# 38 v rows of the first block go through TensorE, and u rows of the third block are taken while it is routed

## The chip, the cores and the metric

The kernel runs on one core of one Trainium2 chip. The metric is device time in microseconds (us), from the start to the end of one execution. The parts of the core that matter here are TensorE (matrix products into PSUM), VectorE and ScalarE (elementwise work), GpSimd (here it only issues gathers), SyncE (it issues the plain loads) and the 16 DMA engines that move the data.

## The reference

One inference step of a hybrid decoder layer, for 512 prompt tokens and 32 sample tokens of width 2048. A token mixer (attention and a linear recurrence) comes first. The change is in what follows it, the PEER part, cut here to its core:

```
q = (xt @ p['peer_wq']).reshape(t, PEER_HEADS, 2, PEER_HALF)     # 8 heads
s1 = einsum('thd,nd->thn', q[:, :, 0], p['peer_k1'])            # 128 keys each
s2 = einsum('thd,nd->thn', q[:, :, 1], p['peer_k2'])
v1, i1 = top_k(s1, 16);  v2, i2 = top_k(s2, 16)
cand = v1[..., :, None] + v2[..., None, :];  best, sel = top_k(cand, 16)
eid  = (i1 * N_KEYS + i2)[sel]                                  # 128 experts of 16384 per token
gate = softmax(best)
u = p['peer_u'][eid]
act = gelu(einsum('tkd,td->tk', u, xt))
coef = gate * act
return einsum('tk,tkd->td', coef, p['peer_v'][eid])
```

All of it is float32. Each token picks 128 experts; each expert has a row of 2048 numbers in the u table and one in the v table.

## The kernel before

The tokens are five blocks: 0 to 3 with 128 tokens each, and 4 with the 32 sample tokens (spread over 128 partitions, four experts side by side, so it has 32 columns). Blocks 0 and 1 are worked first (`g` = 0), blocks 2, 3 and 4 after them (`g` = 1).

*Columns.* One "column" is expert j of all tokens of one block: a gather brings 128 rows of 2048 numbers (1 MB) into a slot, one row for each partition. `COLS` lists all 832 columns in one order, and GpSimd (`fetch_rows`, gather at L231) and VectorE (`use_rows`) go through them in it. A u column is multiplied with the tokens and summed (L242), a v column is scaled with the token's coefficient and added to the block's sum (L248). The first `RING_END` columns go round six slots; after that there are five (`RING2`), since the sixth becomes a buffer for v chunks. A slot is fetched again when its last column has been used. The u columns of block 2 and later wait in fours of heads: 16 columns for each routed head (`s_route`).

*Two ways to the v sum.* Blocks 0, 3 and 4 take their v rows as columns. Blocks 1 and 2 (`DENSE`) go through TensorE: the coefficients are spread over all 16384 experts ("spreading", `build`, L1705), and the whole v table is streamed in 128 chunks of 1 MB and multiplied ("products", L1719). There are two halves of 64 chunks. Spreading goes in batches of four tokens: VectorE makes `hot1` (L1845, L1848), ScalarE `hot2` (absolute differences at L1606, one-hot at L1612), TensorE multiplies, ScalarE empties the bank (`keep`, L1618).

*Order of stage 9*, the last stage, with times of the trace before. Its engines run four separate programs that meet at semaphores:
1. Block 2 to 4 are routed, from 2421 us: TensorE makes queries (L1674) and scores for each of eight heads, VectorE finds the keys and experts of block 2 head by head, with v columns of block 0 in between (8 ahead, then 4 for each head, 2 at the end).
2. First spreading for block 1 (batches 0 to 31), four u columns of block 2 with each, from 2616 us; then for block 2 (batches 32 to 63).
3. First products, from 3021 us, while VectorE takes 112 u columns of block 3 and routes blocks 3 and 4. ScalarE then copies both sums (L1638).
4. Second spreading (batches 64 to 127), from 3469 us, with 48 u columns of blocks 3 and 4.
5. Second products, from 3674 us, while VectorE takes 160 v columns of blocks 4 and 3; the norms and stores end the kernel.

Of the kernel before, what the change touches and what calls it, by code (L numbers as in the profile page):

```python
# [14 lines left out]
P = 128  # L15
# [57 lines left out]
class Steps:  # L73
# [10 lines left out]
    def settle(self):  # L84
# [9 lines left out]
SEGS = ((0, 0, 0, 128), (0, 1, 0, 128), (1, 0, 0, 128), (0, 2, 0, 128), (0, 3, 0, 128), (0, 4, 0, 32),  # L94
        (1, 4, 0, 32), (1, 3, 0, 128))
COLS = [(table, tb, j0 + j) for table, tb, j0, n in SEGS for j in range(n)]
N_COLS = len(COLS)
RING_END = 384


def build_trunk(nc, io):
    with ExitStack() as ctx:
# [101 lines left out]
        s_route = sem("late_heads_routed")  # L204
# [9 lines left out]

        def end_of(table, tb):

            return max(c for c in range(N_COLS) if COLS[c][:2] == (table, tb)) + 1

# [4 lines left out]
        def fetch_rows(g_, upto):  # L223
            for c in range(fetched[0], min(upto, N_COLS)):
                table, tb, j = COLS[c]
                if LAST[c] is not None:
                    g_.wait_ge(s_used, LAST[c] + 1)
# [7 lines left out]

        def use_rows(v, upto):
            for c in range(used[0], upto):
                table, tb, j = COLS[c]
                row, act = ring[SLOT[c]], slot_col(acts0, acts1, tb, j)
                v.wait_ge(s_row[SLOT[c]], 16 * NTH[c])  # L240
                if table == 0:
                    v.tensor_tensor_reduce(row, row, Xn[(0, 1, 0, 0, 1)[tb]], 1.0, 0.0, ALU.mult, ALU.add,  # L242
                                           act).then_inc(s_used, 1)
                else:
                    dst = (h0[:, 0], None, None, h1[:, 1], Xn[0])[tb]
                    if c:
                        v.wait_ge(s_used, c)
                    v.scalar_tensor_tensor(dst, row, act, dst, ALU.mult, ALU.add).then_inc(s_used, 1)  # L248
                used[0] = c + 1

        def use_some(v, n):
            use_rows(v, used[0] + n)
# [8 lines left out]
        def gelu(act, tb):  # L261
            act.wait_ge(s_used, end_of(0, tb))
# [252 lines left out]
        def stage1(g, columns):  # L515
# [4 lines left out]
            with block_() as block:  # L520
# [78 lines left out]
                def _(g_):  # L599
                    if columns:  # L600
                        fetch_rows(g_, used[0] + sum(columns) + RING)
# [80 lines left out]
        def stage2(g, columns):  # L682
# [6 lines left out]
            with block_() as block:  # L689
# [27 lines left out]
                def _(g_):  # L717
                    if columns:
                        fetch_rows(g_, used[0] + RING)
# [79 lines left out]
        def stage3(g, columns):  # L799
# [6 lines left out]
            with block_() as block:  # L806
                @block.gpsimd
                def _(g_):
                    if g:
                        load_cache(g_, 0)  # L810
                        fetch_rows(g_, used[0] + columns * len(its) + RING)
# [125 lines left out]
        def stage4(keys_cols, values_cols):  # L937
# [5 lines left out]
            with block_() as block:  # L943
                @block.gpsimd
                def _(g_):
                    for i in range(1, 32):
# [12 lines left out]
                        fetch_rows(g_, ahead + RING)  # L959
# [128 lines left out]
        def stage5(g, columns):  # L1088
# [8 lines left out]
            with block_() as block:  # L1097
# [18 lines left out]
                def _(g_):  # L1116
                    if columns:
                        fetch_rows(g_, used[0] + columns * NCH + RING)
# [69 lines left out]
        def stage6(g, columns):  # L1188
# [3 lines left out]
            with block_() as block:  # L1192
# [12 lines left out]
                def _(g_):  # L1205
                    if columns:
                        fetch_rows(g_, used[0] + columns * NCH + RING)
# [33 lines left out]
        kkT = at(46368, 2 * NK, "p (a n) -> p a n", a=2)  # L1241
# [5 lines left out]
        def stage7(g, columns):  # L1247
# [7 lines left out]
            with block_() as block:  # L1255
# [6 lines left out]
                def _(act):  # L1262
                    squares(act)
                    act.wait_ge(s_kkt, g + 1)
                    act.activation(kkT, PS[:, 4, 0:2 * NK].rearrange("p (a n) -> p a n", a=2), ACT.Copy).then_inc(s_kke, 1)
# [3 lines left out]
                def _(g_):  # L1269
                    if columns:  # L1270
                        fetch_rows(g_, used[0] + columns + RING)
# [25 lines left out]
        def stage8():  # L1297
# [30 lines left out]
            with block_() as block:  # L1328
# [11 lines left out]
                def _(pe):  # L1340
# [10 lines left out]
                    def scores(c):  # L1351
# [3 lines left out]
                        for i, tb in enumerate(tbs):  # L1355
                            for u in range(2):
                                ins = pe.matmul(key_scores(c, i, u)[0:rows(tb)], qc[:, c % 2, u, i * P:i * P + rows(tb)],
                                                kkT[:, u, :], start=True, stop=True)
# [114 lines left out]
        vrows = [at(o, D) for o in (45472, 47520, RING2 * D)]  # L1473
        iota = const[:, C_IOTA:C_IOTA + NK]
# [27 lines left out]
        s_score3, s_g2s, s_g2b = sem("late_scores_sbuf"), sem("gain_for_samples"), sem("gain_for_block_3")  # L1502
        s_logits, s_exps = sem("late_gate_logits"), sem("late_gate_exp")

        def stage9():
# [22 lines left out]
            def root(act, n):  # L1528
# [5 lines left out]
                else:  # L1534
                    if tb in DENSE:
                        act.wait_ge(s_summed, 4)
                    else:
                        act.wait_ge(s_used, end_of(1, tb))
# [8 lines left out]
            with block_() as block:  # L1547
                @block.sync
                def _(sp_):
# [12 lines left out]
                    sp_.wait_ge(s_used, end_of(0, 2))  # L1562
                    sp_.dma_start(Xn[0], io["norm2_g"][0].partition_broadcast(P)).then_inc(s_g2b, 16)
                    for n in range(3, NK):
# [5 lines left out]
                        if n == NK - 4:  # L1570
                            sp_.wait_ge(s_used, end_of(0, 4))
# [12 lines left out]
                def _(act):  # L1584
# [11 lines left out]
                    def by_slot(b):  # L1596
                        act.wait_ge(s_cutT, b + 1)
                        act.activation(lists[:, :, P * b:P * (b + 1)], PS[:, 4, 0:3 * P].rearrange("p (a t) -> p a t", a=3),
# [16 lines left out]
                    def keep(k, t):  # L1615
                        act.wait_ge(s_spread, k + 1)
                        for a in range(2):
                            ins = act.activation(spread[a][:, :, t:t + 4],  # L1618
                                                 PS[:, k % 4, 0:4 * NH1].rearrange("p (t i) -> p i t", t=4)[:, 32 * a:32 * a + 32],
                                                 ACT.Copy)  # L1620
                        ins.then_inc(s_kept, 1)

                    def build(half, blocks):
# [3 lines left out]
                        for k, t in todo:  # L1627
                            if by_scalar(k):
# [38 lines left out]
                def _(pe):  # L1667
# [10 lines left out]
                    def scores(c):  # L1678
# [5 lines left out]
                        for u in range(2):  # L1684
                            pe.matmul(scores_at(c, 0)[:, u], qc1[:, c % 2, u, 0:P], kkT[:, u, :], start=True, stop=True)
                            pe.matmul(scores_at(c, 1)[:, u], qc1[:, c % 2, u, P:2 * P], kkT[:, u, :], start=True, stop=True)
                            ins = pe.matmul(scores_at(c, 2)[q, u], qc1[:, c % 2, u, 2 * P:GN[1]], kkT[:, u, :],
# [3 lines left out]
                    def turn_lists(b):  # L1691
                        pe.wait_ge(s_cut, b + 1)
                        for a in range(2):
                            pe.transpose(PS[:, 4, a * P:(a + 1) * P], cutf[:, a, :], ident)
                        pe.transpose(PS[:, 4, 2 * P:3 * P], act_cols(acts0, acts1, DENSE[b]), ident).then_inc(s_cutT, 1)

                    def build(half, blocks):
                        for k, t in batches(half, blocks):
                            if by_scalar(k):
                                pe.wait_ge(s_hot2, by_scalar_upto(k))  # L1700
                            pe.wait_ge(s_hot1, k + 1)
                            if k >= 4:
                                pe.wait_ge(s_kept, k - 3)
# [289 lines left out]
```

## Time and profile before

| | before |
|---|---|
| device time, median of 3 runs | 4247.51 us (4239.66 to 4249.35) |
| profiled execution | 4246.32 us |
| its span | 4244.5 us |
| TensorE busy | 3379.0 us, 80% |
| VectorE busy | 2645.2 us, 62% |
| GpSimd busy | 1480.1 us, 35% |
| ScalarE busy | 659.4 us, 16% |
| moved by DMA | 1317.40 MB, 310 GB/s |

The profile is of one execution, in times from the start of its span. A fp32 product is two passes on TensorE and counts as two matmuls in the trace (one in the order of the program). "Granted clock" (PEclk) 1.00 means that TensorE's clock ran at 2.4 GHz, 0.50 at 1.2 GHz; a value between them is a mean over a stretch. "Idle before" in brackets is the time an engine stood still before a row, and what released it.

### The profile page before, as it was taken

To read this page: it belongs to the slowest core of one execution; us is meant where nothing else is said; L and a number is where in the kernel's file an instruction comes from. 1 tells how busy PE (TensorE), PEld (TensorE's weight loads), DVE (VectorE), ACT (ScalarE), POOL (GpSimd) and SP (SyncE) were. 2 spreads that over 40 slices of the span, in tenths; PEclk is the share of its full clock that TensorE was granted. 3 is DMA by queue.
4 is the path that set the end of the run, shared out by engine and by line. 5 is a ranking of instruction groups with operands and counts; after the bars stand their busy time and mean duration, and the time that the engine had idled before them with its cause. 6 is when DMAs were issued, how large, how long until landed. Compare 5 with 4: busy or idle time off the path is not lost. (4 is left out here: it accounts for less than half of the span.)

```text
span 4244.5 us, 33253 instructions
## 1 busy us (share of the span) xinstructions
PE 3379.0 (80%) x12703; PEld 2272.9 (54%) x12703; DVE 2645.2 (62%) x3869; ACT 659.4 (16%) x1645; POOL 1480.1 (35%) x868
## 2 busy tenths in 40 slices
PE   7979999959857888889998693213899986799990
PEld 6858888847634333367776562113544445544430
DVE  2350000666986666465556689998767777766668
ACT  2430000102222222100000101223200027400010
POOL 0000000014534565434445445885233222322236
PEclk9989999979978888899999896555799985699995
DMA  5424444457966999989989787996599987799999
GB/s 167 131 90 159 149 149 158 131 201 290 400 250 269 424 423 424 389 318 343 363 329 366 302 319 304 415 420 287 242 421 419 421 341 258 276 424 423 424 422 374
DMA packets 367904, 1317.40 MB, mean 310 GB/s; under 512 B 19541, under 2 KB 237302, under 8 KB 238594
## 3 DMA queue, kind: packets, MB, share of 16 engines
q0 software_dynamic: 124416, 939.58, 54.4%
q1 hardware_dynamic: 242542, 375.35, 25.0%
q8 instruction: 100, 1.64, 0.2%
q10 hardware_dynamic: 788, 0.36, 0.0%
q14 instruction: 58, 0.48, 0.0%
HBM read 1308.38 MB, written 6.83 MB: 310 GB/s over the span
## 5 line engine op out<-in xcount | busy, mean ns | idle before, releaser
L231 POOL DMA_INDIRECT area<-in_peer_u_dram,area x544 | 941.7, 1731 | 2017.5 <-DVE area L242 929.3
L242 DVE CUSTOM_DVE_ANT_0 area<-area 128x2048 f32<-128x2048 f32 x544 | 1230.4, 2289 | 275.8 <-DMA area<-in_peer_u_dram,area 274.0
L1719 PE MATMUL PS<-area 128*128 128x512 f32 x2048 | 879.3, 592 | 0.0
L248 DVE SCALAR_TENSOR_TENSOR area<-area 128x2048 f32<-128x2048 f32 x288 | 677.0, 2351 | 193.4 <-DMA area<-in_peer_v_dram,area 167.5
L231 POOL DMA_INDIRECT area<-in_peer_v_dram,area x288 | 481.6, 1672 | 692.2 <-DVE area L248 600.7
L1719 PEld LDWEIGHTS PS<-area 128*128 128x128 f32 x2048 | 389.1, 190 | 489.8 <-issue 489.8
L1705 PE MATMUL PS<-area 128*128 128x64 f32 x1024 | 247.5, 426 | 352.0 <-issue 231.9
L1133 PE MATMUL PS<-area 128*128 128x256 f32 (+1 forms) x2048 | 474.3, 394 | 20.0 <-DMA area<-in_w_in_dram 15.0
L1133 PEld LDWEIGHTS PS<-area 128*128 128x128 f32 x2048 | 390.1, 191 | 102.0 <-DMA area<-in_w_in_dram 15.5
L1705 PEld LDWEIGHTS PS<-area 128*128 128x128 f32 x1024 | 227.0, 328 | 373.5 <-issue 260.6
L1182 DVE TENSOR_TENSOR area<-area,PS 128x256 f32<-128x256 f32 (+1 forms) x32 | 14.0, 437 | 461.1 <-PE PS L1143 461.1
L559 PE MATMUL PS<-area 128*128 128x256 f32 (+1 forms) x1280 | 284.9, 384 | 14.1 <-DMA area<-in_w_in_dram 14.1
L1218 PE MATMUL PS<-area 128*128 128x256 f32 (+1 forms) x1280 | 281.2, 382 | 18.6 <-DMA area<-in_w_out_dram 15.2
L1218 PEld LDWEIGHTS PS<-area 128*128 128x128 f32 (+1 forms) x1280 | 222.8, 175 | 77.0 <-DMA area<-in_w_out_dram 15.7
L559 PEld LDWEIGHTS PS<-area 128*128 128x128 f32 (+1 forms) x1280 | 224.9, 177 | 72.1 <-DMA area<-in_w_in_dram 16.4
L1143 PE MATMUL PS<-area 128*128 128x256 f32 (+1 forms) x1024 | 237.3, 392 | 0.0
L1143 PEld LDWEIGHTS PS<-area 128*128 128x128 f32 x1024 | 194.6, 190 | 40.1
L548 PE MATMUL PS<-area 128*128 128x256 f32 (+1 forms) x512 | 125.3, 410 | 44.8 <-PEq L1328 35.4
L1674 PE MATMUL PS<-area 128*128 128x288 f32 x512 | 131.2, 419 | 30.5 <-PEq L1255 20.6
L1606 ACT ACTIVATE area<-area 128x128 f32<-128x128 f32 x448 | 142.2, 394 | 31.6 <-PE PS L1705 31.5
L987 PE MATMUL PS<-area 128*64 128x512 f32 x256 | 142.4, 644 | 0.0
L548 PEld LDWEIGHTS PS<-area 128*128 128x128 f32 x512 | 101.8, 200 | 67.7 <-issue 36.8
(296 smaller groups left out, 2600.7 us busy)
## 6 DMA issues: line engine op xcount, KB each, us to landing
area<-in_peer_v_dram SPq DMA_DIRECT2D x128, 1024.0 KB, 9.1
area<-in_w_in_dram SPq DMA_DIRECT2D x56, 2048.0 KB, 8.1
area<-in_w_out_dram SPq DMA_DIRECT2D x16, 2048.0 KB, 9.3
area<-in_peer_wq_dram SPq DMA_DIRECT2D x16, 2048.0 KB, 9.5
area<-in_w_att_up_dram SPq DMA_DIRECT2D x16, 1024.0 KB, 5.5
area<-in_w_lru_up_dram SPq DMA_DIRECT2D x16, 1024.0 KB, 8.1
area<-in_peer_u_dram,area POOLq DMA_INDIRECT x544, 10.9
area<-in_x_prompt_dram SPq DMA_DIRECT2D x8, 1024.0 KB, 7.2
```

Source lines behind the costliest of these rows:

```text
L231: g_.indirect_dma_start(ring[SLOT[c]], None, io[("peer_u", "peer_v")[table]][0], bass.IndirectOffsetOnAxis(ap=slot_col(eid0, eid1, tb, j), ...
L242: v.tensor_tensor_reduce(row, row, Xn[(0, 1, 0, 0, 1)[tb]], 1.0, 0.0, ALU.mult, ALU.add, act).then_inc(s_used, 1)
L248: v.scalar_tensor_tensor(dst, row, act, dst, ALU.mult, ALU.add).then_inc(s_used, 1)
L548: ins = pe.matmul(PS[:, n % 4, 0:n_], W[:, c % 2, d, j * P:(j + 1) * P], xnT[g][:, d, :], start=d == 0, stop=d == DC - 1)
L559: ins = pe.matmul(PS[:rows(tb), 4 + k % 2, 0:HC], xnT[g][:, d, i * P:i * P + rows(tb)], W[:, a, d, :], start=d == 0, stop=d == DC - 1)
L987: pe.matmul(PS[64 * bb:64 * bb + 64, qd, :], qbd[:, 2 * pr + bb, gg, :], KTs[:, U % 4, :], start=gg == 0, stop=gg == 3).then_inc(s_sc, 1)
L1133: ins = pe.matmul(PS[:, 4 * part + 2 * (i % 2) + x, 0:n_], W[:, part, d, x * P:(x + 1) * P], xnT[g][:, d, :], start=d == 0, stop=d == DC - 1)
L1143: ins = pe.matmul(PS[:, 4 * part + 2 * (i % 2) + x, 0:n_], up[:, AC * part + d, x * P:(x + 1) * P], src[:, d, :], start=d == 0, stop=d == ...
L1218: ins = pe.matmul(PS[:rows(tb), k % 8, 0:HC], mT[g][:, d, i * P:i * P + rows(tb)], W[:, c % 2, d, :], start=d == 0, stop=d == DC - 1)
L1606: ins = act.activation(hot2[:, k % 2, i, :], iota, ACT.Abs, bias=lists[:, 1, t + i:t + i + 1], scale=-1.0)
L1705: ins = pe.matmul(PS[:, k % 4, NH1 * i:NH1 * (i + 1)], hot2[:, k % 2, i, :], hot1[:, k % 2, i, :], start=True, stop=True)
L1719: ins = pe.matmul(PS[:, 4 * b + q, :], spread[i // 32][:, i % 32, P * b:P * (b + 1)], vrows[n % 3][:, 512 * q:512 * (q + 1)], start=False, ...
```

## The change

`COLS` gets a new order. The first 90 v columns of block 0 stay on VectorE, as before. The last 38 (`V0_LATE`) move behind 112 u columns of block 3, between the other columns of the second spreading. They are for TensorE (`for_tensor`): for each, ScalarE makes a diagonal matrix of the coefficients, and TensorE multiplies it with the gathered rows into banks 4 to 7, on top of block 0's sum so far. ScalarE copies the result back (`s_first`) before the second products start. The u columns of block 2 move up into the place of the 38: four with each head from the second on, three with each batch of the first spreading, four after it. `cut_list(0)` moves ahead of the heads. The spreading uses three banks in turn instead of four, the lists bank 3 instead of 4, and the transposed keys a buffer for each group, so that the first three v chunks can be loaded without waiting for the scores.

```diff
-SEGS = ((0, 0, 0, 128), (0, 1, 0, 128), (1, 0, 0, 128), (0, 2, 0, 128), (0, 3, 0, 128), (0, 4, 0, 32),
-        (1, 4, 0, 32), (1, 3, 0, 128))
+V0_FIRST, V0_LATE = 90, 38
+def late_before(k):
+    return min(V0_LATE, (V0_LATE * (k - 63) + 63) // 64)
+def column_order():
...
+    late, beside = cols(1, 0, V0_FIRST, P), cols(0, 3, 112, P) + cols(0, 4, 0, NS)
+    order = cols(0, 0, 0, P) + cols(0, 1, 0, P) + cols(1, 0, 0, V0_FIRST) + cols(0, 2, 0, P) + cols(0, 3, 0, 112)
+    for k in range(64, 128):
+        order += late[late_before(k - 1):late_before(k)]
+        if k % 4 < 3:
+            order.append(beside.pop(0))
+    return order + cols(1, 4, 0, NS) + cols(1, 3, 0, P)
-RING_END = 384
+RING_END = 2 * P + V0_FIRST
...
-                    sp_.wait_ge(s_ks, 2 * PH)
-                    chunk(0)
-                    chunk(1)
-                    sp_.wait_ge(s_used, RING_END)
-                    chunk(2)
+                    for n in range(3):
+                        chunk(n)
...
+                    def diagonal(i):
+                        if i >= 2:
+                            act.wait_ge(s_v0, i - 1)
+                        j = V0_FIRST + i
+                        act.activation(diag[:, i % 2, :], ident, ACT.Copy, scale=acts0[:, j:j + 1]).then_inc(s_diag, 1)
                     def build(half, blocks):
...
                         for k, t in todo:
+                            if half:
+                                for i in range(late_before(k - 1), late_before(k)):
+                                    diagonal(i)
...
+                    act.wait_ge(s_route, 2 * PH + 2)
                     build(1, [0, 1])
+                    act.wait_ge(s_v0, V0_LATE)
+                    act.activation(h0[:, 0], PS[:, 4:8, :].rearrange("p a n -> p (a n)"), ACT.Copy).then_inc(s_first, 1)
...
+                    def late_v0(i):
+                        c = late_cols[i]
+                        if i == 0:
+                            pe.wait_ge(s_summed, 2)
+                            for q in range(4):
+                                pe.matmul(PS[:, 4 + q, :], ident, h0[:, 0, 512 * q:512 * (q + 1)], start=True, stop=False)
+                        pe.wait_ge(s_diag, i + 1)
+                        pe.wait_ge(s_row[SLOT[c]], 16 * NTH[c])
+                        for q in range(4):
+                            ins = pe.matmul(PS[:, 4 + q, :], diag[:, i % 2, :], ring[SLOT[c]][:, 512 * q:512 * (q + 1)],
+                                            start=False, stop=i == V0_LATE - 1)
+                        ins.then_inc(s_v0, 1)
                     def build(half, blocks):
                         for k, t in batches(half, blocks):
+                            if half:
+                                for i in range(late_before(k - 1), late_before(k)):
+                                    late_v0(i)
...
-                    pe.wait_ge(s_summed, 2)
+                    pe.wait_ge(s_first, 1)
                     products(1)
...
-                    use_some(v, 8)
+                    cut_list(0)
                     for head in range(PH):
...
-                        use_rows(v, min(used[0] + 4, end_of(1, 0)))
-                    cut_list(0)
-                    use_rows(v, end_of(1, 0))
+                        if head:
+                            use_some(v, 4)
                     v.wait_ge(s_lists, 1)
                     for k, t in batches(0, [0]):
                         coefficients(0, k, t)
-                        use_some(v, 4)
+                        use_some(v, 3)
+                    use_rows(v, end_of(0, 2))
```

On TensorE, from the first products to the second ones, the program before reads (L1719 products, L1705 batches, L1713 the sums so far as identity products):

```order
L1713 MATMUL PS<-area 128x512 x8
L1719 MATMUL PS<-area 128x512 x512
L1705 MATMUL PS<-area 128x64 x256
L1713 MATMUL PS<-area 128x512 x8
L1719 MATMUL PS<-area 128x512 x512
```

In the changed program the same place begins with block 0's sum (L1757), and each v row (L1761, four products) stands ahead of one batch (L1776, four products) or of two:

```order
L1790 MATMUL PS<-area 128x512 x512
L1757 MATMUL PS<-area 128x512 x4
L1761 MATMUL PS<-area 128x512 x4
L1776 MATMUL PS<-area 128x64 x4
L1761 MATMUL PS<-area 128x512 x4
L1776 MATMUL PS<-area 128x64 x8
L1761 MATMUL PS<-area 128x512 x4
L1776 MATMUL PS<-area 128x64 x8
```

The 64 batches stood in one piece; now 38 v rows stand between them, and 26 of the batches follow another batch directly.

On VectorE, the end of a head in stage 9 and the start of the next, before (L248 v columns, L1812 the experts of the head before, L1755 the largest keys):

```order
L1810 TENSOR_REDUCE area<-area 128x16
L1812 SCALAR_TENSOR_TENSOR area<-area 128x16
L248 SCALAR_TENSOR_TENSOR area<-area 128x2048 x4
L1755 MAX area<-PS 128x8 x2
L1758 MAX_INDEX area<-area,PS 128x8 x2
```

And in the changed program, from the second head on (L281 u columns, an operation and the reading of its sum each, four such pairs):

```order
L1881 TENSOR_REDUCE area<-area 128x16
L1883 SCALAR_TENSOR_TENSOR area<-area 128x16
L281 ISA area<-area 128x2048
L281 ISA area 128x1
...
L1826 MAX area<-PS 128x8 x2
L1829 MAX_INDEX area<-area,PS 128x8 x2
```

Four v columns have become four u columns, whose gathers wait for a routed head.

## Rows read from the trace of the kernel before

**Rows 1.** The page's chain that ended last, by engine and line, shares of the span.
```profile
PE PS L1719 10%; DMA area<-in_peer_v_dram,area 9%; POOL area L231 8%; PE PS L1705 4%; DVE area L248 3%; ACT area L1612 1%; PE PS L1674 1%; ACT area L1618 1%; DMA area<-in_peer_wq_dram 1%; DVE area L1858 0%; DMA area<-in_peer_u_dram,area 0%;
```

**Rows 2.** Stretches of stage 9: columns in the first line.
```profile
core 0: us, PE busy (x) PEld busy (x) DVE busy (x) ACT busy (x) POOL busy (x), PEclk, DMA share, GB/s
2421.20:2616.20 195.00, 145.99 (x611) 111.48 (x611) 159.93 (x374) 15.31 (x38) 79.25 (x39) 0.87 0.78 293
2616.20:2935.80 319.60, 62.10 (x256) 56.98 (x256) 310.75 (x320) 71.43 (x223) 269.94 (x123) 0.50 0.99 408
...
3469.20:3673.60 204.40, 126.09 (x513) 114.10 (x513) 161.06 (x226) 145.40 (x451) 47.16 (x48) 0.51 0.71 252
3673.60:4244.50 570.90, 461.78 (x1056) 200.85 (x1056) 389.39 (x175) 17.84 (x21) 208.39 (x155) 0.90 0.98 407
```

**Rows 3.** Timeline of TensorE and VectorE in the routing: start, us, operation, [idle before].
```profile
2466.84 18.04 PE L1674 MATMUL PS<-area 128*128 128x288 f32 x64 [9.72 <-DMA area<-in_peer_wq_dram]
...
2486.57 15.79 PE L1674 MATMUL PS<-area 128*128 128x288 f32 x64
...
2504.05 15.79 PE L1674 MATMUL PS<-area 128*128 128x288 f32 x64
...
2486.68 0.50 DVE L1755 MAX8 area<-PS 128x8 f32<-128x128 f32 x2 [10.73 <-PE PS L1687]
...
2495.75 9.73 DVE L248 SCALAR_TENSOR_TENSOR area<-area 128x2048 f32<-128x2048 f32 x4
...
2514.47 9.73 DVE L248 SCALAR_TENSOR_TENSOR area<-area 128x2048 f32<-128x2048 f32 x4
```

**Rows 4.** Timeline of VectorE, two u columns of block 3 in succession.
```profile
3026.01 2.28 DVE L242 CUSTOM_DVE_ANT_0 area<-area 128x2048 f32<-128x2048 f32 x1
...
3028.22 2.28 DVE L242 CUSTOM_DVE_ANT_0 area<-area 128x2048 f32<-128x2048 f32 x1
```

**Rows 5.** The chain in order of time, first products: start, us, what.
```profile
3029.75 439.48 PE PS L1719 x1024
```

**Rows 6.** Timeline, both ends of the second spreading.
```profile
3467.24 0.42 DVE L1845 TENSOR_TENSOR area<-area 128x256 f32<-128x256 f32 x1
...
3469.25 3.65 ACT L1638 ACTIVATE area<-PS 128x2048 f32<-128x2048 f32 x2 [11.85 <-PE PS L1719]
...
3474.90 1.94 PE L1705 MATMUL PS<-area 128*128 128x64 f32 x8 [5.69 <-issue]
...
3673.61 10.15 PE L1713 MATMUL PS<-area 128*128 128x512 f32 x16 [0.63 <-ACT area L1618]
```

**Rows 7.** Timeline, one batch of the second spreading.
```profile
3479.99 0.45 ACT L1618 ACTIVATE area<-PS 128x128 f32<-128x128 f32 x2 [0.90 <-PE PS L1705]
...
3480.32 0.72 ACT L1612 ACTIVATE area<-area 128x512 f32<-128x512 f32 x1
...
3481.10 1.97 PE L1705 MATMUL PS<-area 128*128 128x64 f32 x8 [1.14 <-ACT area L1612]
```

**Rows 8.** Groups of 3474 to 3673.6: busy us, mean ns | idle before.
```profile
L1606 ACT ACTIVATE area<-area 128x128 f32<-128x128 f32 x253 | 80.3, 395 | 0.0
...
L1705 PE MATMUL PS<-area 128*128 128x64 f32 x512 | 126.1, 428 | 77.7 <-ACT area L1612 72.0 <-issue 5.7
```

**Rows 9.** Timeline of TensorE, eight 128x128 passes, at full and half clock.
```profile
255.64 1.16 PE L831 MATMUL PS<-area 128*128 128x128 f32 x8 [0.59 <-DVE area L877]
...
276.49 2.08 PE L831 MATMUL PS<-area 128*128 128x128 f32 x8 [1.22 <-DVE area L877]
```

**Rows 10.** Stretches of TensorE alone: us, busy (passes), granted clock, DMA share, GB/s.
```profile
1246.20:1249.40 3.20, 3.15 (x15) 0.50 0.68 218
...
3673.60:3679.60 6.00, 5.99 (x7) 0.50 0.00 0
...
1672.80:1676.20 3.40, 1.95 (x16) 0.99 1.00 426
1676.50:1678.40 1.90, 0.00 (x0) 0.50 1.01 410
245.60:270.60 25.00, 17.98 (x131) 1.00 0.00 1
```

More of the change, by code:

```diff
@@ L92, with cols @@
 RING, RING2 = 6, 5
-SEGS = ((0, 0, 0, 128), (0, 1, 0, 128), (1, 0, 0, 128), (0, 2, 0, 128), (0, 3, 0, 128), (0, 4, 0, 32),
-        (1, 4, 0, 32), (1, 3, 0, 128))
-COLS = [(table, tb, j0 + j) for table, tb, j0, n in SEGS for j in range(n)]
+V0_FIRST, V0_LATE = 90, 38
+def late_before(k):
+    return min(V0_LATE, (V0_LATE * (k - 63) + 63) // 64)
+def column_order():
+    def cols(table, tb, first, end):
+        return [(table, tb, j) for j in range(first, end)]
+    late, beside = cols(1, 0, V0_FIRST, P), cols(0, 3, 112, P) + cols(0, 4, 0, NS)
[5 more added lines that the diff above has]
+    return order + cols(1, 4, 0, NS) + cols(1, 3, 0, P)
+COLS = column_order()
 N_COLS = len(COLS)
-RING_END = 384
+RING_END = 2 * P + V0_FIRST
 def build_trunk(nc, io):
@@ L213, in build_trunk, with for_tensor, used_by @@
             LAST.append(earlier[-1] if earlier else None)
+        def for_tensor(c):
+            table, tb, j = COLS[c]
+            return table == 1 and tb == 0 and j >= V0_FIRST
+        TURN = [sum(for_tensor(e) == for_tensor(c) for e in range(c)) for c in range(N_COLS)]
         def end_of(table, tb):
             return max(c for c in range(N_COLS) if COLS[c][:2] == (table, tb)) + 1
+        def used_by(table, tb):
+            return TURN[end_of(table, tb) - 1] + 1
         def slot_col(tile0, tile1, tb, j):
@@ L600, in _ @@
                     if columns:
-                        fetch_rows(g_, used[0] + sum(columns) + RING)
+                        fetch_early(g_, used[0] + sum(columns) + RING)
                 @block.vector
@@ L718, in _ @@
                     if columns:
[L719 removed]
+                        fetch_early(g_, used[0] + RING)
                 @block.tensor
@@ L810, in _ @@
                         load_cache(g_, 0)
-                        fetch_rows(g_, used[0] + columns * len(its) + RING)
+                        fetch_early(g_, used[0] + columns * len(its) + RING)
                 @block.tensor
@@ L1117, in _ @@
                     if columns:
-                        fetch_rows(g_, used[0] + columns * NCH + RING)
+                        fetch_early(g_, used[0] + columns * NCH + RING)
                 @block.tensor
@@ L1206, in _ @@
                     if columns:
-                        fetch_rows(g_, used[0] + columns * NCH + RING)
+                        fetch_early(g_, used[0] + columns * NCH + RING)
                 @block.tensor
@@ L1270, in _ @@
                     if columns:
-                        fetch_rows(g_, used[0] + columns + RING)
+                        fetch_early(g_, used[0] + columns + RING)
                 @block.vector
```

64 lines of the change are left out of this document (37 added, 27 removed).

## The prediction

> **What bounds the kernel now.** I read the page's chain first. It is spread over TensorE's products with the v table (10%), gathers of v rows (9%) and the GpSimd issue of gathers (8%) [rows 1], so no one engine bounds the whole and each stretch has to be read alone. The view of stretches does that [rows 2]. While block 2 is routed (2421 to 2616 us) TensorE is busy for 146 of 195 us and VectorE for 160. In the first spreading (2616 to 2936) the DMA share is 0.99: 128 u rows are gathered and reduced. The first products then keep TensorE busy without a break, 1024 passes in 439.48 us [rows 5]. The second spreading (3469 to 3674) is the odd one: DMA share 0.71, TensorE 126 us busy of 204, at half clock. In the last stretch (571 us) the DMA engines are full again (0.98).
>
> The change takes 38 v rows from VectorE in the routing stretch, lets u rows of block 2 take their place, and sends the 38 through TensorE in the second spreading, where both DMA and TensorE have room. The sum is therefore a gain up to the first products and a cost in the second spreading.
>
> **The gain, step by step.** (1) Head 0 to head 1. Before, TensorE waits 9.72 us for a query weight load that shares the DMA engines with v gathers, and then needs 18.04 us for a pass that takes 15.79 later [rows 3]. In the changed program no gather is issued there (the ring's 90 v columns are used up, and u rows wait for head 0), so the load finds free engines, and head 1 starts at 2486.7 - 9.7 - 2.3 = 2474.7. (2) Heads 1 to 7. Before, one head costs VectorE 18.72 us (2495.75 to 2514.47), of which 9.73 are four v rows [rows 3]. One u row follows the other at 2.21 us [rows 4], so four take 8.84 and a head 17.83. TensorE's head takes 17.48 (2486.57 to 2504.05 [rows 3]) and just doesn't bound. Seven heads end at 2474.7 + 7 x 17.83 = 2599.5; a batch's two VectorE operations, 0.42 each as the one in [rows 6], come first, and the first spreading begins its u rows at 2600.3 instead of 2616.2: 15.9 us gained. (3) First spreading. 128 rows take 319.6 us [rows 2], 2.50 each; VectorE's own work is 4 x 2.21 + 0.84 = 9.7 of the 10.0 of a batch. Now 28 rows are done before, and each of 32 batches has three: 7.5 us of gathers, 7.5 of VectorE. 32 x 7.5 and 4 rows x 2.5 are 250: 69.6 gained. Together 85.5 us. From below it is 70 (28 rows at 2.50, if the routing stretch gives nothing), from above 95 (38 rows at 2.50). I take 85, since each step has its row. The three early loads of v chunks now stand beside the last query weights; they add 3 MB in a stretch whose DMA share is 0.78, so I cost them at nothing. Without that cover the last weight load comes up to 7 us late.
>
> The 112 u rows of block 3 and the first products move together: VectorE begins the second half's first batch at 3467.24, TensorE ends at 3469.25 [rows 6]. Neither gets new work there.
>
> **The cost in the second spreading.** Before, it is 204.4 us [rows 2]: 5.7 until the first batch [rows 6], then 64 batches of 3.11. In a batch TensorE works 1.97 and waits 1.14 for ScalarE, which empties the batch (0.45 for two pieces) and makes the next one-hot (0.72) [rows 7]. These stand in one chain, so TensorE's new work lies beside ScalarE's only in part. Now 38 of 64 batches have a v row ahead. ScalarE makes its diagonal between emptying and one-hot; TensorE then does four products with 512 columns, eight passes in the trace's count. At 439.48/1024 = 0.429 us a pass [rows 5] a row is 3.43 us, and 6.87 at half clock. The gap ahead of it is 0.37 until the emptying's second piece is issued, 0.39 for the diagonal (a 128x128 on ScalarE takes 395 ns [rows 8]) and 0.05 for the handover: 0.81. The one-hot hides under the row. A batch at full clock is not in the trace: eight passes of another 128x128 kind took 1.16 at full and 2.08 at half clock [rows 9], and by that ratio the 1.97 become 1.10.
>
> - At full clock: 38 x (0.81 + 3.43 + 1.10) = 203; 26 batches without a row x (1.14 + 1.10) = 58.
> - At half clock: 38 x (0.81 + 6.87 + 1.97) = 367; 26 x 3.11 = 81.
> - Start: TensorE waits for both copies of the sums (3.65 us), then loads block 0's sum with eight identity passes. Sixteen 512-column passes after a spell of batches took 10.15 us [rows 6]; 3.43 of that is the first row, counted above. 3.75 + 10.15 - 3.43 = 10.5.
> - End: ScalarE empties the last batch (0.37) and copies block 0 (half of 3.65) before TensorE goes on: 2.3 with the handovers.
>
> So the second spreading takes 274 us if the clock holds and 461 if it stays low: the clock decides. It read half in the whole spreading, batches alone do not bring it up [rows 2]. A dense run does: from 3673.6 it was half for 6 us, then full; in an earlier stage 3.2 us of dense matmuls from 1246.2 were at half rate [rows 10]. And it falls after weak work: in 1672.8 to 1676.2 TensorE did sixteen 8-column matmuls, 1.95 us busy, and the clock was half from then on [rows 10]. Against this stands a stretch of 25 us with 72% busy and full clock throughout [rows 10]. The changed spreading has 26 places where between two rows lie a batch, 1.14 us of waiting, a second batch and 0.81 of waiting: 4.2 us with only batches, the work that never raised the clock. I expect it to fall in most of them, and the row behind to begin at half rate. Between 3.2 and 6.0 us at half rate lose 1.6 to 3.0, middle 2.3; with a fall in two places of three and 0.5 for the slower batch, 2.8 x 2/3 = 1.9 per place, 26 x 1.9 = 49. The spreading is 274 + 49 = 323 us, 118.6 more than 204.4.
>
> The Trainium skill ("TensorE: Matmul & The Clock Gate", section "Why this matters for your kernels") asks only that there be no long idle gaps between bursts of matmuls. By that rule nothing falls here, as no gap is above 1.2 us, and the time is that of the first rival. The weak work at 1672.8 [rows 10], where the gaps were short as well, speaks against reading it so.
>
> **Other edits.** The new order puts 86 gathers instead of 48 into the second spreading: at 2.50 us 215 us, below 274, hidden. Bank 3 instead of 4 for the lists, three banks for batches instead of four (batch k waits for batch k-3, emptied two cycles earlier) and the second key tile cost nothing: all but 5.7 of TensorE's waiting there is for ScalarE's one-hot [rows 8]. The last stretch has the same v rows and chunks to move through DMA engines that are full [rows 2]; it shifts as a whole.
>
> **Sum.** The profiled execution took 4246.3 us (span 4244.5, and 1.8 around it), 1.2 under the median of the runs, 4247.5. 4246.3 - 85 + 118.6 = 4280.
>
> **Rivals.**
> - The clock holds. Place: the 26 lone batches of the second spreading; price: the 49 us; it decides once fewer than a third of them make it fall. For it: the 25 us at 72% busy. Against it: the spreading's half clock now. 4246.3 - 85 + 274 - 204.4 = 4231, faster by 0.4%.
> - The clock stays half: runs of 6.87 us are too short to bring it back for long. For it: 6 us were needed at 3673.6. Against it: 3.2 were enough at 1246. 4246.3 - 85 + 461 - 204.4 = 4418.
> - The gathers become the bound. In the last stretch GpSimd issues 155 in 570.9 us [rows 2], 3.68 each, as five slots go round once per gather. 86 x 3.68 = 316, so 4246.3 - 85 + 316 - 204.4 = 4273. Against it: there the v chunks share the DMA engines, and here they don't.
> - The change doesn't cost what it adds: TensorE's new work hides in its 77.7 us of waiting [rows 8], and the spreading keeps its 204 us: 4161. Against it: 38 x 3.43 = 130 us don't fit in 78.
>
> **How the numbers follow.** Forecast 4280, with its own range 4255 to 4320: chance 0.58. Clock holds 0.17, clock stays half 0.10, gathers bound 0.07, all hidden 0.04, unseen 0.04. The range 4225 to 4345 takes in the first rival and the gathers and leaves out the half clock, the hidden case and the unseen, 0.18. A difference of 0.2% (8.5 us) is about what a measurement can tell from none. Faster: the hidden case and the clock that holds, 0.21. Within 0.2%: 0.08, the lower edge of the forecast and of the gathers. Slower: the rest, 0.71.
>
> **What would show it.** Right: the first products begin near 2945 instead of 3030 and the wait for the third query weights is gone (steps 1 to 3); the second spreading lasts about 323 us at a granted clock between 0.6 and 0.9. Wrong: a clock of 1.00 there (274 us, faster) or of 0.50 (461); TensorE waiting for gathers there more than for ScalarE; or, for the gain, VectorE waiting for u rows while block 2 is routed.

## The result, and the profile after

| | before | after |
|---|---|---|
| device time, median of 5 runs | 4247.51 us | 4264.94 us (4260.71 to 4268.64) |
| profiled execution, its span | 4246.32, 4244.5 us | 4268.64, 4266.8 us |
| TensorE busy | 3379.0 us | 3498.3 us |
| VectorE busy | 2645.2 us | 2555.4 us |

The ratio of after to before is 1.0038, 95% interval [1.0024, 1.0053]: slower by 17 us, where 33 were forecast. The same kernel timed again in the last experiments came to 1.0045 [1.0028, 1.0062]. The profiled execution is the slowest of its five; the sums below are made against it, 22.3 us over the profile of before.

The stretches of stage 9 (routing of block 2, first spreading, second spreading, last stretch; columns as in [rows 2]) show where this comes from:

```profile
2417.90:2596.00 178.10, 143.39 (x611) 110.06 (x611) 131.87 (x388) 17.64 (x44) 54.81 (x32) 0.89 0.72 270
2596.00:2850.00 254.00, 62.07 (x256) 56.99 (x256) 247.94 (x265) 69.11 (x216) 215.34 (x97) 0.50 0.99 406
3383.80:3695.80 312.00, 246.11 (x825) 136.67 (x824) 160.87 (x226) 157.79 (x489) 92.91 (x86) 0.86 0.80 290
3695.80:4266.80 571.00, 461.64 (x1056) 200.57 (x1056) 389.36 (x175) 18.22 (x22) 212.37 (x155) 0.90 0.98 409
```

Routing fell from 195.0 to 178.1 us and the first spreading from 319.6 to 254.0; the second spreading rose from 204.4 to 312.0; the last stretch is the same 571. The chain in order of time has the first products as long as in [rows 5], 85.41 us earlier:

```profile
2944.34 439.48 PE PS L1790 x1024
```

So 85.4 us were gained before the first products end, and 107.9 lost between there (3383.8) and the first product of the second half (3696.1): the difference is 22.5.

**The gain** can be read in TensorE's timeline. The third query weights, waited for 9.72 us in [rows 3], are there in time, and the pass takes 15.79 instead of 18.04 us (the first row below is two passes):

```profile
2417.92 33.92 PE L1727 MATMUL PS<-area 128*128 128x288 f32 x128 [20.63 <-PEq L1295]
...
2453.53 15.79 PE L1727 MATMUL PS<-area 128*128 128x288 f32 x64
...
2471.01 15.79 PE L1727 MATMUL PS<-area 128*128 128x288 f32 x64
```

With 22 of the 38 v rows back in the routing (the run with 16 rows on VectorE, below) TensorE waits 15.40 us for these weights again. In the chain the u rows of two heads stand 17.92 us apart, where the v rows of [rows 3] stood 18.72 apart (a row's two operations count as two, so x8 are four rows):

```profile
2480.27 8.85 DVE area L281 x8
2498.19 8.85 DVE area L281 x8
```

**The cost** can be read at the start of the second spreading on TensorE (L1757 loads block 0's sum, L1761 is a v row, L1776 a batch):

```profile
3387.63 6.17 PE L1757 MATMUL PS<-area 128*128 128x512 f32 x8 [3.83 <-ACT area L1688]
3393.64 3.60 PE L1761 MATMUL PS<-area 128*128 128x512 f32 x8
3397.07 1.00 PE L1776 MATMUL PS<-area 128*128 128x64 f32 x8
3398.89 3.70 PE L1761 MATMUL PS<-area 128*128 128x512 f32 x8 [0.82 <-ACT area L1668]
3402.43 1.00 PE L1776 MATMUL PS<-area 128*128 128x64 f32 x8
3404.57 1.11 PE L1776 MATMUL PS<-area 128*128 128x64 f32 x8 [1.14 <-ACT area L1653]
3406.50 5.29 PE L1761 MATMUL PS<-area 128*128 128x512 f32 x8 [0.82 <-ACT area L1668]
```

A row behind one batch takes 3.70 us. The row behind two batches, at 3406.50, takes 5.29: 1.6 more. The stretches of TensorE alone (busy, granted clock, DMA share, GB/s) show that the clock is still full in the second batch, half at the row's start, and full again before the row ends:

```profile
3404.60:3406.40 1.80, 1.08 (x8) 0.98 1.01 369
3406.50:3407.50 1.00, 1.00 (x1) 0.50 0.93 385
3407.50:3411.60 4.10, 4.10 (x8) 0.73 0.96 332
3410.50:3411.60 1.10, 1.10 (x4) 1.00 0.99 410
```

Call this a fall of the clock. It doesn't always come ahead of the row. The next row behind two batches begins at the full clock, which falls inside it:

```profile
3415.70 5.40 PE L1761 MATMUL PS<-area 128*128 128x512 f32 x8 [0.82 <-ACT area L1668]
```

```profile
3415.70:3416.50 0.80, 0.80 (x2) 1.00 0.99 420
3416.60:3417.60 1.00, 1.00 (x2) 0.50 1.07 279
```

In the whole spreading 23 of the 38 rows take over 5 us. The group of the rows sums them up (busy us, mean ns | idle before):

```profile
L1761 PE MATMUL PS<-area 128*128 128x512 f32 x304 | 179.5, 745 | 30.4 <-ACT area L1668 30.4
```

### The profile page after: what moved, and what is told of

The parts are those of the page before. It is cut to its first block and busy times, and to the rows that moved or that the text cites. A ratio compares the mean times of both kernels' runs of the same rounds, so it can differ in the third digit from the quotient of the medians.

```text
span 4266.8 us, 33879 instructions
## 1 busy us (share of the span) xinstructions
PE 3498.3 (82%) x13015; PEld 2297.4 (54%) x13015; DVE 2555.4 (60%) x3831; ACT 672.5 (16%) x1684; POOL 1430.0 (34%) x868
## 5 line engine op out<-in xcount | busy, mean ns | idle before, releaser
L263 POOL DMA_INDIRECT area<-in_peer_u_dram,area x544 | 922.2, 1695 | 2075.1 <-POOLq L1368 906.9
L281 DVE CUSTOM_DVE_ANT_0 area<-area 128x2048 f32<-128x2048 f32 x544 | 1229.9, 2289 | 291.0 <-DMA area<-in_peer_u_dram,area 289.1
L1790 PE MATMUL PS<-area 128*128 128x512 f32 x2048 | 879.3, 592 | 0.0
L286 DVE SCALAR_TENSOR_TENSOR area<-area 128x2048 f32<-128x2048 f32 x250 | 587.7, 2351 | 188.7 <-DMA area<-in_peer_v_dram,area 166.8
L263 POOL DMA_INDIRECT area<-in_peer_v_dram,area x288 | 450.2, 1563 | 706.7 <-DVE area L286 507.9
L1790 PEld LDWEIGHTS PS<-area 128*128 128x128 f32 x2048 | 389.3, 190 | 489.7 <-issue 489.1
L1173 PEld LDWEIGHTS PS<-area 128*128 128x128 f32 x2048 | 391.2, 191 | 86.7 <-DVE area L1207 5.9
L1776 PE MATMUL PS<-area 128*128 128x64 f32 x1024 | 188.1, 349 | 243.5 <-issue 164.2
L1776 PEld LDWEIGHTS PS<-area 128*128 128x128 f32 x1024 | 178.1, 260 | 274.3 <-issue 215.0
L1183 PEld LDWEIGHTS PS<-area 128*128 128x128 f32 x1024 | 196.0, 192 | 50.8 <-DMA area<-in_w_lru_up_dram 10.2
L1761 PE MATMUL PS<-area 128*128 128x512 f32 x304 | 179.5, 745 | 30.4 <-ACT area L1668 30.4
```

The lines of the kernel that those rows point to most:

```text
L263: g_.indirect_dma_start(ring[SLOT[c]], None, io[("peer_u", "peer_v")[table]][0], bass.IndirectOffsetOnAxis(ap=slot_col(eid0, eid1, tb, j), ...
L1173: ins = pe.matmul(PS[:, 4 * part + 2 * (i % 2) + x, 0:n_], W[:, part, d, x * P:(x + 1) * P], xnT[g][:, d, :], start=d == 0, stop=d == DC - 1)
L1183: ins = pe.matmul(PS[:, 4 * part + 2 * (i % 2) + x, 0:n_], up[:, AC * part + d, x * P:(x + 1) * P], src[:, d, :], start=d == 0, stop=d == ...
L1761: ins = pe.matmul(PS[:, 4 + q, :], diag[:, i % 2, :], ring[SLOT[c]][:, 512 * q:512 * (q + 1)], start=False, stop=i == V0_LATE - 1)
L1776: ins = pe.matmul(PS[:, k % 3, NH1 * i:NH1 * (i + 1)], hot2[:, k % 2, i, :], hot1[:, k % 2, i, :], start=True, stop=True)
L1790: ins = pe.matmul(PS[:, 4 * b + q, :], spread[i // 32][:, i % 32, P * b:P * (b + 1)], vrows[n % 3][:, 512 * q:512 * (q + 1)], start=False, ...
```

## The experiments

All were timed against the kernel before in the same job. "Spreading" is the time from the end of the first products to the first product of the second half, in the profiled execution: 204.4 us before, 312.3 after.

**Is it the clock? The lone batches filled.** The theory is that the rows behind two batches lose time to the clock; the rival is that the row itself, or its gather, is late there. In the 26 places where no row stands ahead of a batch, two products are added that nobody reads:

```diff
+                                if late_before(k - 1) == late_before(k):
+                                    for _ in range(2):
+                                        pe.matmul(PS[:, 3, 0:256], ident, const[:, C_IOTA:C_IOTA + 256], start=True, stop=True)
```

> The changed kernel with two products of 256 columns, whose result nobody reads, in TensorE's wait between two batches that have no row between them (26 places). Theory (clock): they fit in the 1.14 us of waiting (4 passes, 0.86 us at full clock), the clock stays at 1.00, all rows take 3.54 us, the spreading falls from 312 to 273 us and the kernel to about 4226. Rival (gathers): more work on TensorE changes nothing or costs up to 26 x 0.9 = 23 us: 4265 to 4288.

4231.19 us, ratio 0.9955 [0.9938, 0.9972]; spreading 273.5, granted clock 0.99:

```profile
3384.90:3658.30 273.40, 231.11 (x928) 137.81 (x928) 161.54 (x226) 158.04 (x490) 103.87 (x86) 0.99 0.88 329
```

TensorE's timeline (L1772 the added products, L1779 a batch):

```profile
3403.61 1.00 PE L1779 MATMUL PS<-area 128*128 128x64 f32 x8
3404.45 1.08 PE L1772 MATMUL PS<-area 128*128 128x256 f32 x4
3405.75 1.10 PE L1779 MATMUL PS<-area 128*128 128x64 f32 x8 [0.22 <-ACT area L1653]
3407.68 3.70 PE L1761 MATMUL PS<-area 128*128 128x512 f32 x8 [0.82 <-ACT area L1668]
```

and the group of the rows:

```profile
L1761 PE MATMUL PS<-area 128*128 128x512 f32 x304 | 140.5, 605 | 30.4 <-ACT area L1668 30.4
```

The added products lie in the wait for ScalarE (1.14 becomes 0.22 behind 1.08 of work), and the same row now takes 3.70. All rows together take 39.0 us less, the spreading 38.8 less: the falls of the clock explain that whole part, 39.0 / 23 = 1.70 us each on average. Of the 107.9 us lost, 38.8 are the falls; the other 69.1 are the new work with the clock held.

**Rows first.** Theory: only two batches in a row make the clock fall. So one row is put ahead of each of the first 38 batches, and the 26 others come last:

```diff
-    return min(V0_LATE, (V0_LATE * (k - 63) + 63) // 64)
+    return max(0, min(V0_LATE, k - 63))
```

> The 38 v rows stand one ahead of each of the first 38 batches of the second spreading; the last 26 batches have none. Theory (the clock falls between rows that have two batches between them, and the row behind costs 1.6 us more): no such place is left among the rows, each row with its batch takes 5.36 us, 38 x 5.36 = 204, the last 26 batches fall to half clock and take 3.11 each, 81; with 10 for the start and 2 for the end the spreading is 297 us instead of 312, the kernel 4250. Rival (the 86 gathers set the pace, 3.63 us each): the first 38 batches hold 67 gathers, 243 us, and the rest does not shrink: 312 or more, 4265.

4255.02 us, ratio 1.0009 [1.0000, 1.0019], no difference that can be told; spreading 294.7. Two stretches, among the rows and in the batches behind them:

```profile
3395.00:3595.00 200.00, 169.55 (x597) 92.85 (x596) 90.70 (x127) 92.17 (x295) 82.04 (x65) 1.00 0.89 331
3600.00:3679.00 79.00, 48.96 (x206) 44.17 (x204) 62.85 (x89) 56.17 (x176) 25.05 (x21) 0.52 0.79 280
```

Where a row follows every batch the clock holds, and the 38 rows take 140.5 us here too; in batches alone it is half.

**What the rows themselves cost.** Of each late row only 64 of its 2048 columns are multiplied, so block 0's sum lacks the rest; the gathers and diagonals stay:

```diff
-                        for q in range(4):
-                            ins = pe.matmul(PS[:, 4 + q, :], diag[:, i % 2, :], ring[SLOT[c]][:, 512 * q:512 * (q + 1)],
-                                            start=False, stop=i == V0_LATE - 1)
-                        ins.then_inc(s_v0, 1)
+                        pe.matmul(PS[:, 4, 0:64], diag[:, i % 2, :], ring[SLOT[c]][:, 0:64],
+                                  start=False, stop=i == V0_LATE - 1).then_inc(s_v0, 1)
```

> The changed kernel, but of each of the 38 v rows TensorE multiplies only the first 64 of 2048 columns (block 0's sum lacks the rest). The gathers, the diagonals and the waits stay. Theory (TensorE's own work is the cost): a row with its batch takes 3.4 us, a batch alone 3.11 at half clock; 38 x 3.4 + 26 x 3.11 + 12 = 222 us instead of 312, the kernel 4175. Rival (gathers): the spreading keeps its 312 us, 4265.

4185.82 us, ratio 0.9848 [0.9831, 0.9864]; spreading 228.8. The stretch:

```profile
3384.60:3613.40 228.80, 151.63 (x596) 132.66 (x596) 158.21 (x226) 158.05 (x490) 124.46 (x86) 0.52 0.97 394
```

and VectorE's u rows in it:

```profile
L281 DVE CUSTOM_DVE_ANT_0 area<-area 128x2048 f32<-128x2048 f32 x48 | 109.9, 2290 | 57.6 <-DMA area<-in_peer_u_dram,area 57.6
```

The DMA share is 0.97 and VectorE waits 57.6 us for gathers: 86 gathers set about 229 us (2.66 each), well under the 273.5 of the spreading at full clock. The gathers do not bound the spreading of the changed kernel.

**The kernel before with filled waits.** Theory: batches alone run at half clock because TensorE waits, not because of what a batch is. Two unread products ahead of each batch of the second spreading, in the kernel before:

```diff
+                            if half:
+                                if k == 64:
+                                    pe.wait_ge(s_summed, 2)
+                                for _ in range(2):
+                                    pe.matmul(PS[:, 7, 0:256], ident, const[:, C_IOTA:C_IOTA + 256], start=True, stop=True)
```

> The kernel before with the same two products of 256 columns ahead of each batch of the second spreading. Theory (the clock is what slows this stretch): the clock comes up to 1.00, a batch takes 1.04 + 1.14 on TensorE, and VectorE (0.84 a batch, 2.21 a u row, 48 rows) becomes the bound with some 160 us; 204 us become 165, the kernel 4208. Rival (ScalarE's chain alone sets the pace, whatever the clock): the fillers lengthen it, 4247 to 4300.

4210.0 us, ratio 0.9903 [0.9887, 0.9920]; spreading 162.1:

```profile
3481.10:3643.20 162.10, 131.63 (x769) 103.05 (x769) 154.04 (x223) 145.40 (x451) 45.02 (x48) 0.98 0.89 312
```

The clock reads 0.98 instead of the 0.51 of [rows 2], and 42 us of the spreading go with work that computes nothing. Whether it is the shorter wait or the 256 columns of the added products that bring the clock up was not told apart.

**The gain by itself.** The changed kernel without u rows among the heads: four with each batch of the first spreading, as before.

```diff
-                        if head:
-                            use_some(v, 4)
...
-                        use_some(v, 3)
+                        use_some(v, 4)
```

> The changed kernel without u rows among the heads: none with a head, four with each of the 32 batches as before. Theory (28 rows of the first spreading were taken while TensorE routes): the heads run at TensorE's 17.5 us instead of 17.9, and the first spreading takes 320 us again instead of 251; together 67 us more than the changed kernel, 4332. Rival (the gain comes from the v rows that are gone from the routing, whatever takes their place): the gain stays, 4265 to 4280.

4312.35 us, ratio 1.0151 [1.0130, 1.0172]: 47 above the changed kernel's 4264.94, not 67. In the profiles the first products begin 573.7 us after the queries, against 526.4: 47.3 later. The first u row there, in VectorE's timeline, shows what I had left out:

```profile
2578.12 2.28 DVE L281 CUSTOM_DVE_ANT_0 area<-area 128x2048 f32<-128x2048 f32 x1
```

Without rows among the heads the first spreading begins 158.3 us after the queries instead of 179.4 (2597.34 in the changed kernel), 21 us sooner, which takes most of the difference from the 67 forecast: 67 - 21 = 46. Against the 608.6 us of the kernel before, this run is 34.9 sooner, from the 38 v rows that left the routing; the other 47.3 come from taking u rows in their place.

The same run held a surprise: its second spreading, with the same order and waits, took 293.2 us, and only 12 of its rows took over 5 (its profiled execution, 4298.92, is the lowest of its four, and only 30.3 us over that of the changed kernel):

```profile
L1761 PE MATMUL PS<-area 128*128 128x512 f32 x304 | 161.4, 680 | 30.4 <-ACT area L1668 30.4
```

**Order or moment?** So the changed kernel was run again unedited, and with two or five unread products ahead of block 0's sum (the line below, `range(5)` in the other), which move the start of the spreading by a few microseconds.

```diff
+                            for _ in range(2):
+                                pe.matmul(PS[:, 3, 0:256], ident, const[:, C_IOTA:C_IOTA + 256], start=True, stop=True)
```

Unedited:

> The changed kernel once more, nothing edited, to see whether the number of v rows that begin at half clock belongs to the order of the instructions or to the moment at which the second spreading starts. In the profile of the changed kernel 23 of 26 such rows took 5.1 us or more (all 38 rows together 179.5 us against 140.5 without a fall, 1.7 each); in the variant without u rows among the heads the same order with the same waits had 12. Theory A (the order decides; something else made the other variant differ): 23 again, spreading 312 us. Theory B (the moment decides): another number is possible here too, and the spreading is 273 + 1.7 for each fall.

Two products:

> Two unread products of 256 columns ahead of the eight identity passes that load block 0's sum; nothing else. Theory A (the order decides): 23 falls, spreading 312 + 1 to 2, time 1 to 2 us above the changed kernel. Theory B (the moment decides): between 10 and 26 falls, another number than in the unedited kernel, and a spreading of 273 + 1 to 2 + 1.7 for each fall (292 to 319).

Five products:

> Five such products instead of two. Theory A: 23 falls, spreading 312 + 2.7 to 5. Theory B: a number of falls that differs from both others, spreading 273 + 2.7 to 5 + 1.7 for each fall; a rare case would be under 10 falls (the rows and the batches keep in step with what lets the clock fall), spreading under 292.

| | median us | spreading us | rows over 5 us | all rows us |
|---|---|---|---|---|
| unedited | 4267.79 | 306.4 | 19 | 173.1 |
| two products | 4269.78 | 313.0 | 21 | 178.8 |
| five products | 4274.13 | 312.5 | 22 | 177.5 |

The unedited kernel's rows this time:

```profile
L1761 PE MATMUL PS<-area 128*128 128x512 f32 x304 | 173.1, 722 | 30.5 <-ACT area L1668 30.5
```

The same program had 23 falls in one execution and 19 in another, and the spreading was 5.9 us shorter: the order alone does not set the number. For each row over 5 us it is (173.1 - 140.5) / 19 = 1.72 us on average, 1.82 with two products, 1.68 with five, and 20.9 / 12 = 1.74 in the variant without u rows among the heads. What in the moment decides was not found. The two shifts gave 21 and 22, both between the 19 and 23 of the unedited kernel, so they show nothing of the shift itself.

**A better place for the rows.** VectorE takes a column with three of every four batches of the second spreading. In the fourth it is given a v row: 16 late rows there, none on TensorE, and 22 of the 38 back in the routing (10 ahead of head 0); the third v chunk waits for them again, as before.

```diff
+        elif late_v:
+            order.append(late_v.pop(0))
...
-                        if k % 4 < 3:
+                        if k % 4 < 3 or (k - 64) // 4 < V0_VECTOR:
                             use_some(v, 1)
```

> No v row on TensorE. 16 of block 0's v rows go into the second spreading on VectorE, one in each fourth batch, which has no u row; the other 22 stay ahead of and among the heads. Theory (VectorE has room for a row in 16 of the 64 batches): its batch is 0.84 + 2.21 = 3.05 us, under TensorE's 3.11, so the spreading keeps some 205 us, and 16 rows less before it are 16 x 2.5 = 40 us: 4210. Rival (five slots cannot bring 64 rows in 200 us): one row in 3.6 us makes the spreading 230 us: 4236.

4205.47 us, ratio 0.9890 [0.9873, 0.9906]; spreading 204.4, as in the kernel before, with the clock at half:

```profile
3433.00:3637.40 204.40, 126.04 (x513) 114.04 (x513) 196.25 (x242) 145.54 (x451) 62.13 (x64) 0.51 0.95 331
```

Then both: 16 rows on VectorE, 12 on TensorE, 10 ahead of head 0, and the two unread products in each of the 52 places without a row; block 0's sum is added last (`fill` is the pair of products of the first experiment).

```diff
-V0_FIRST, V0_LATE = 90, 38
+V0_VECTOR, V0_LATE = 16, 12
+V0_FIRST, V0_TENSOR = 128 - 28, 128 - 12
...
+                                if late_before(k - 1) == late_before(k):
+                                    fill(3)
```

> 28 v rows in the second spreading, 16 on VectorE and 12 on TensorE, with the two unread products wherever no row stands ahead of a batch; block 0's sum is added after the rows instead of before. Theory (clock): TensorE 12 + 64 x 2.25 + 12 x 3.11 = 193 us, VectorE 64 x 3.05 = 195: the spreading stays near 205, and 28 rows less before it give some 75 us: 4175. Rival (gathers): 76 rows at 3.2 us are 243 us: 4213.

4182.36 us, ratio 0.9834 [0.9815, 0.9853]: the best of all, faster than both kernels. The spreading took 227.5 us, not 205. Its stretch:

```profile
3380.40:3607.90 227.50, 177.74 (x825) 118.48 (x824) 194.79 (x242) 150.57 (x463) 153.33 (x76) 0.92 0.93 356
```

and three rows in VectorE's timeline:

```profile
3442.55 2.29 DVE L284 CUSTOM_DVE_ANT_0 area<-area 128x2048 f32<-128x2048 f32 x1
...
3445.56 2.28 DVE L284 CUSTOM_DVE_ANT_0 area<-area 128x2048 f32<-128x2048 f32 x1
...
3448.57 2.35 DVE L289 SCALAR_TENSOR_TENSOR area<-area 128x2048 f32<-128x2048 f32 x1
```

VectorE, with a row in every batch, needs 3.01 us for a batch where it waits for nothing: 64 x 3.01 = 193 of the 227.5. So it is close to the bound, but it doesn't explain the whole: in the spreading it also waits 17 us for gathers:

```profile
L284 DVE CUSTOM_DVE_ANT_0 area<-area 128x2048 f32<-128x2048 f32 x48 | 109.8, 2288 | 17.0 <-DMA area<-in_peer_u_dram,area 17.0
```

And the added products do not hold the clock everywhere here (0.92). Six of the 12 rows on TensorE take 5.2 to 5.4 us. The first of them stands behind batches that still wait 1.01 us in spite of the added products; such a batch begins about 0.1 us after VectorE has made its `hot1`, in the trace's times (L1787 is a batch, L1768 a row):

```profile
3484.74 1.08 PE L1759 MATMUL PS<-area 128*128 128x256 f32 x4
3486.83 1.08 PE L1787 MATMUL PS<-area 128*128 128x64 f32 x8 [1.01 <-ACT area L1658]
3488.73 5.40 PE L1768 MATMUL PS<-area 128*128 128x512 f32 x8 [0.82 <-ACT area L1673]
```

What each of these costs the kernel no run shows.

**Fillers where the clock is low anyway.** The same with two unread products ahead of every second batch of block 2's first spreading:

```diff
+                            elif blocks == [1] and k % 2:
+                                fill(7)
```

> As e6, with the unread products also ahead of every second batch of block 2's first spreading (86 us at half clock in both kernels). Theory (clock): TensorE is 0.7 busy there, at full clock the stretch falls to some 70 us and the kernel 15 us below e6. Rival (VectorE sets the pace there): no change against e6, or some us more.

4205.25 us, ratio 0.9890 [0.9874, 0.9907], 23 us worse than without them. The stretch:

```profile
2830.00:2960.00 130.00, 82.10 (x328) 73.15 (x329) 84.02 (x198) 45.95 (x151) 23.42 (x13) 0.54 0.32 128
```

and the added products in it:

```profile
L1759 PE MATMUL PS<-area 128*128 128x256 f32 x61 | 29.6, 635 | 0.0
```

The clock stayed near half (0.54), so a pass of the products took 635 ns on average instead of the 392 of the second spreading, and they lay in the way.

## Why the prediction was right or wrong

- **Gain, steps 1 to 3: right.** 85 forecast, 85.4 measured. Of that, 3.3 us lie ahead of the change: the queries began at 2417.92 instead of 2421.20. That start lies between 2415.2 and 2430.5 in the profiles here, and two programs that are the same up to there, the kernel before and the one with filled waits, have 2421.20 and 2430.52. So the closeness of the two numbers is in part luck. From the queries to the first products it was 608.6 before and is 526.4: 82.1. Head to head 17.92 (forecast 17.83); the first spreading 254 (forecast 250).
- **Second spreading at full clock: right.** 274 forecast; with the clock held by fillers it took 273.5, and the kernel 4231.19 us. That is the first rival's time, 4231, so that rival had the right price for a case that occurred in no unaided execution profiled here.
- **The falls: the mechanism was right, the size was off.** This is the step that failed: "with a fall in two places of three and 0.5 for the slower batch, 2.8 x 2/3 = 1.9 per place, 26 x 1.9 = 49". Measured are 23 falls, more than the 17 put there, of 1.70 us, less than the 2.3, and no slower batch: both batches of each place took at most 1.11 us, and the clock fell at the row, in 11 of the 23 only 0.7 to 0.9 us after it had begun, where the prediction has the row begin at half rate. The term is 39.0 in place of 49, which puts the spreading at 273.5 + 39.0 = 312.5 (312.3 read) in place of 323. These 10.7 and the 0.4 more gain are all but 0.3 of the 11.4 us between 4280 and the profiled 4268.64; the other 3.7 to the median are the choice of execution, and the number of falls, 23 or 19, is alone enough to make such a difference.
- **The rule of the Trainium skill** ("TensorE: Matmul & The Clock Gate", "Why this matters for your kernels") that I weighed, no long idle gaps, does not foretell this trace: the clock fell with no gap above 1.14 us, and 1.08 us of unread work in that gap held it. Two other passages of the Trainium skill, both in "TensorE: Matmul & The Clock Gate", bear on it: "A second HAM failure mode: psum-queue depth-cycling" says of a kernel in another number format that short idle times between groups of products made the clock go down and up, as in this trace. "What's actually happening" says that the number of slow products at a kernel's start differs between runs of the same kernel; the falls here, 23 and 19, are in the middle of one.
- **The clock stays half** (4418): wrong, it reads 0.86 over the spreading and is back to full before the row shown ends, 1.00 in its last 1.1 us. **The gathers bound** (4273): its time is near the result, but the gathers alone set 229 us, and TensorE waited for no gather in the spreading: its 30.4 us ahead of the rows are for ScalarE's diagonals. **Hidden** (4161): wrong, taking the products away leaves 228.8 of 312.3.
- **Other edits at nothing: right.** Waits on the emptied banks show nowhere in the spreading's groups, and the last stretch is 570.7 against 570.9.

## What to carry to other kernels

Work moved onto an idle engine is paid at that engine's rate at the clock it will have there: read the granted clock of the stretch, and what stands between its dense pieces. Where short waits leave TensorE at half clock, a few products that nobody reads, no longer than the wait, can be worth more than moved work (42 us in the kernel before). They are no sure remedy: with waits of 1.01 us still left, six of 12 rows met a fall all the same, and where the products don't bring the clock up, they only lie in the way (23 us lost). Before loading another engine, look for the one that has a free turn in the same loop: VectorE had one in four, and taking it gave 46 us without touching TensorE.

## What the runs showed of the hardware that I had not expected

- The same program, with the same order and waits, had 23 rows slowed by a clock fall in one execution and 19 in another; a close variant had 12, none in the first 18 of its 38 rows.
- Of the 23 falls 11 came in the 0.82 us in which TensorE stood still ahead of a row, 11 inside the row and one at the end of the batch ahead of it; a slowed row took 1.68 to 1.82 us more on average in the five profiled executions with 38 rows and falls.
- Two unread 256-column products per batch, 1.08 us, raised the granted clock of a whole spreading from 0.51 to 0.98; with VectorE loaded more and rows added, the same products left it at 0.92.
